# Stick-breaking attention with the values as the stationary operand and the weights streamed 256 wide

## The chip, the cores and the metric

The kernel runs on the 8 cores of one Trainium2 chip. Each core computes 128 of the 1024 tokens and needs nothing from the others. The metric is the device time of the slowest core in microseconds (us). Every core has five engines with a queue each, in order: TensorE (PE, with its weight loads as PEld), VectorE (DVE), ScalarE (ACT), GpSimd (POOL) and SyncE (SP), which here only issues DMAs. They meet through semaphores.

## The reference, cut to what matters

One decoder layer: a mixer (gMLP gating beside stick-breaking attention), cross-attention into 256 memory tokens, a squared-ReLU MLP. The parts that the change touches:

```python
# stick-breaking attention, 8 heads of 64, per block of 128 queries
z = einsum('bhtd,bhsd->bhts', qb, kb) * scale
log_a = log_sigmoid(z) + (total - cum)          # cum: cumsum of log_sigmoid(-z)
a = where(causal, exp(log_a), 0.0)
outs.append(einsum('bhts,bhsd->bhtd', a, vb))
...
b_out = head_rms(sb)                            # each head by its own rms
# cross-attention
k, v = split((mem_n @ w_ckv).reshape(b, m, 2, X_HEADS, X_HEAD_DIM))
scores = einsum('bshd,bmhd->bhsm', q, k) / sqrt(X_HEAD_DIM)
```

## The kernel before, in words

Every number of fp32 that goes into a product is kept as two fp32r tiles, hi (a rounded copy, made by ScalarE, L330 and L331) and lo (the rest, made by VectorE, L335 and L336). A product is three matmuls, hi by hi, hi by lo and lo by hi (`three`, L1189 to L1191). The weights come as 1 MB units by DMA on SP's queue, are rounded by ScalarE (L330) and their rest taken by VectorE (L376), and a unit's place in SBUF is loaded again when TensorE has used it.

The stage of the change works on eight heads, h = 0 to 7, one pass of a loop each, with the same loop written out on each of the engines. In pass h:

- **TensorE** turns the 8 blocks of 128x128 of head h's weights a (`turn_a`, L1195, when POOL has `weighed` them) into PSUM banks 0 and 1; forms the output of head h-1 (`attend`, L1324: 16 matmuls of 128 columns, a_T as stationary operand, hi and lo, and the values, 64 columns hi beside 64 lo, as the moving one, into 128 columns of bank 2); forms the logits of head h+3 (`logits`, L1265 to L1268) in banks 4 to 7, while there is such a head; and then does other work: `mem_keys` (24 matmuls of 256 columns, the keys of the memory, transposed) in passes 0, 1, 2, 5, 6 and 7, and `mix` (6 matmuls of 128 columns) in passes 3 and 4. After the loop come `mem_keys(7)`, `attend(7)`, and the product of the merged rows with the output weights (`rows_product`).
- **ScalarE** copies the memory keys of an earlier pass out of PSUM (`mem_keys_hi`), copies head h's turned weights (`a_hi`, two of 128x512, after `pv_done` h-1), does 1 - beta and beta of head h+2 (L639 and L645, two sigmoids of 128x1024), and rounds weight units in between (in pass 4 the two pieces of a unit stand between `a_hi` and the sigmoids).
- **VectorE** does `mem_keys_lo`, then `a_lo` (two of 128x512), then what other work the pass has, then the scan of head h+2 over the keys (L950). In pass 4 and after the loop `join_values` (L960, a reduction of 128x512 to 128x256) adds the hi and lo columns of four heads from bank 2 into the tile O (called gate_v in the rows, as they share an address).
- **POOL** multiplies beta by the scanned product (`weigh`, L519), which releases `turn_a` of that head.

The order of all queues is written out by hand. Tiles of the trace: beta and one_minus_beta are the sigmoids, a_T the turned weights, mem_keys_T the memory keys, w_raw, w_hi and w_lo the weight units, ps the PSUM.

Of the kernel before, what the change touches and what calls it, by code (L numbers as in the profile page):

```python
# [112 lines left out]

MEM_BANK = (3, 3, 3, 3, 4, 6, 7, 6) + (3, 2, 3, 2, 3, 6, 3, 3)


def bank_before(n):

    return max((m + 1 for m in range(n) if MEM_BANK[m] == MEM_BANK[n]), default=KC)

# [13 lines left out]
def build(nc, first, x_later, x_rows, x_own, mem_t, mem_rows, weights, small, w_spatial, v_gain, final_gain, y):  # L134
# [51 lines left out]
    WSP = at("w_spatial_masked", [P, GROUPS, P], F32, 120)  # L186
    GB = at("gate_gain", [P, HALF], F32, 122)
    WT = at("w_spatial_T", [P, 2, GROUPS, P], F32R, 124)
    SQO = at("attn_squares", [P, HALF], F32, 120)
# [67 lines left out]
    def sem(name):  # L257
# [28 lines left out]
    kv2_done, kv2_hi, kv2_lo = (sem("kv2_" + n) for n in ("done", "hi", "lo"))  # L286
    z_done, sig, scanned, weighed, t_done, at_hi, at_lo, pv_done, o_done = (
        sem(n) for n in ("z_done", "sig", "scanned", "weighed", "t_done", "at_hi", "at_lo", "pv_done", "o_done"))
    o_sq, o_summed, o_scaled = (sem("on_" + n) for n in ("sq", "summed", "scaled"))
# [127 lines left out]
    with block:  # L417
# [69 lines left out]
        def _(pool):  # L487
# [7 lines left out]
                               pattern=[[-1, P]], channel_multiplier=1).then_inc(made, 1)  # L495

# [55 lines left out]
        def _(act):  # L552
# [94 lines left out]
            def a_hi(h):  # L647
# [43 lines left out]
            for h in range(HEADS):  # L691
                if h < 4:
                    mem_keys_hi(h)
                a_hi(h)
                if h == 6:
                    act.wait_ge(gated, GROUPS)
                    nc.scalar.activation(SQG[:, :], U[:, :], ACT.Square).then_inc(a_sq, 1)
                if h >= 6:
                    mem_keys_hi(h - 2)
                if h == 4:  # L700
                    weights_hi(act, U_K2 + 3)
                if h + 2 < HEADS:
                    one_minus_betas(h + 2)
                    betas(h + 2)
                if h == 0:
                    act.wait_ge(gv_scaled, 1)
                    split_hi(VN[:, 0, :], GV[:, :]).then_inc(vn_hi, 1)
                if h == 1:
                    weights_hi(act, U_K2 + 2)
                if h == 5:  # L710
                    act.wait_ge(o_done, 1)
                    nc.scalar.activation(SQO[:, quarts[0]], O[:, quarts[0]], ACT.Square).then_inc(o_sq, 1)
                    weight_hi(act, U_V2[0], 0)
                if h == 6:
                    weight_hi(act, U_V2[0], 1)
                    weights_hi(act, U_OUT_A)
                if h == 7:
                    merged_hi(0)
                    weight_hi(act, U_OUT_A + 1, 0)
                    mem_keys_hi(6)  # L720
# [153 lines left out]
        def _(dve):  # L874
# [81 lines left out]

            def join_values(half):

                dve.wait_ge(pv_done, 4 * half + 4)
                nc.vector.tensor_reduce(O[:, quarts[half]].rearrange("p (h d) -> p h d", d=HD),  # L960
                                        PS[:, 2, :].rearrange("p (h a d) -> p h d a", a=2, d=HD), AX.X, ALU.add).then_inc(o_done, 1)

            def mem_keys_lo(f):
                dve.wait_ge(kv2_hi, f + 1)
                split_lo(K2T[:, 1, f, :], PS[:, MEM_BANK[f], quarts[0]], K2T[:, 0, f, :]).then_inc(kv2_lo, 1)

# [35 lines left out]
            def mem_values_lo(i):  # L1002
                h, mb = divmod(i, MB)
                dve.wait_ge(kv2_hi, KC + i + 1)
                split_lo(V2[:, 1, mb, tok(h, QUART)], PS[:, MEM_BANK[KC + i], quarts[0]], V2[:, 0, mb, tok(h, QUART)], RSM[:, mb:mb + 1]).then_inc(kv2_lo, 1)

            for h in range(HEADS):
                if h < 4:
                    mem_keys_lo(h)
                a_lo(h)  # L1010
                if h == 4:
                    join_values(0)
                if h == 6:
                    group_sum(SA, SQG[:, :], GROUPS, a_sq, 1, a_summed)
                if h >= 6:
                    mem_keys_lo(h - 2)
                if h == 1:
# [24 lines left out]
                if h == 7:  # L1042
                    weight_lo(dve, U_V2[0], 1)
                    merged_lo(0)
                    weight_lo(dve, U_OUT_A, 0)
                    mem_keys_lo(6)
# [3 lines left out]
            mem_keys_lo(7)  # L1050
            join_values(1)
            weight_lo(dve, U_OUT_A + 1, 1)
# [132 lines left out]
        def _(pe):  # L1185
# [141 lines left out]

            lo_half, hi_half = range(4), range(4, KC)

            def mem_keys(f):  # L1330

                if f == 0:
                    pe.wait_ge(u_gelu, 1)
                elif f == 4:

                    pe.wait_ge(sig, 2 * HEADS - 2)
                elif f in (5, 6):

                    pe.wait_ge(sig, 2 * HEADS)
                else:  # L1340
                    pe.wait_ge(kv2_lo, bank_before(f))
                for k in range(KC):
                    u = U_K2 + 2 * (f // 4) + k // 4
                    wait_unit(u, k % 4)
                    pe.wait_ge(m_lo, k + 1)
                    cols = tok(f % 4)
                    last = three(PS[:, MEM_BANK[f], quarts[0]], W_HI[PLACE[u]][:, k % 4, cols], W_LO[PLACE[u]][:, k % 4, cols],
                                 MEM_HI[:, k, :], MEM_LO[:, k, :], k == 0, k == KC - 1)
                    if f % 4 == 3 and k == 3:
                        last.then_inc(w_used, 1)  # L1350
                last.then_inc(kv2_done, 1)

            def mix(groups):

                pe.wait_ge(kv2_lo, 4)
                pe.wait_ge(vn_lo, 1)
# [5 lines left out]
            for h in range(HEADS):  # L1362
# [100 lines left out]

            pe.wait_ge(kv2_lo, KC)
            rows_product(rows_of(H1_T), h1_ready, 6, U_CQ, lo_half).then_inc(w_used, 1)
# [20 lines left out]
            def turn_probs(h):  # L1486
                pe.wait_ge(s_exp, h + 1)
                if h:
                    pe.wait_ge(pt_lo, h)
                else:  # L1490
                    pe.wait_ge(kv2_lo, KC + 4)
                turn(lambda mb: E[:, h, tok(mb)], 2, range(MB), range(MB)).then_inc(pt_turned, 1)

            def cross_attend(h):
                pe.wait_ge(pt_lo, h + 1)

                pe.wait_ge(kv2_lo, KC + (MB * h + MB if h else 6))
                if h == 1:
# [159 lines left out]
```

## Time and profile before

| | us |
|---|---|
| median of 3 runs | 338.27 (338.22 to 338.66) |
| the profiled execution | 339.06 |
| its span on the slowest core, core 6 | 337.1 |
| spans of the 8 cores | 333.5 to 337.1 |
| PE busy | 326.5 (97%) |
| DVE busy | 256.3 (76%) |
| ACT busy | 236.5 (70%) |
| POOL busy | 33.9 (10%) |

A row of the timeline gives the start of an instruction (or of a merged run of equal ones), the time to its end, the engine, the line, output and inputs, and in brackets how long the engine stood idle before it and who released it. Instructions on one engine overlap: the start of the next comes before the end of the last, so a cost on an engine's queue is read from start to start (the pitch), and a result is there at the end. The loop over heads takes the span from 120.9 to 165.5 us.

### The profile page before, as it was taken

To read this page: it belongs to the slowest core of one execution; us is meant where nothing else is said; L and a number is where in the kernel's file an instruction comes from. 1 tells how busy PE (TensorE), PEld (TensorE's weight loads), DVE (VectorE), ACT (ScalarE), POOL (GpSimd) and SP (SyncE) were. 2 spreads that over 40 slices of the span, in tenths; PEclk is the share of its full clock that TensorE was granted. 3 is DMA by queue.
4 is the path that set the end of the run, shared out by engine and by line. 5 is a ranking of instruction groups with operands and counts; after the bars stand their busy time and mean duration, and the time that the engine had idled before them with its cause. 6 is when DMAs were issued, how large, how long until landed. Compare 5 with 4: busy or idle time off the path is not lost.

```text
span 337.1 us, 4591 instructions; the slowest of 8 cores (333.5 to 337.1 us)
## 1 busy us (share of the span) xinstructions
PE 326.5 (97%) x1786; PEld 280.4 (83%) x1786; DVE 256.3 (76%) x297; ACT 236.5 (70%) x330; POOL 33.9 (10%) x39
## 2 busy tenths in 40 slices
PE   6999999999999999999999999999999999999993
PEld 5888888888888799999989988997788888887772
DVE  1773306997755997999969788879869987877794
ACT  4776824764857968586636788688789977877942
POOL 1000020000000352426010010000220000000000
PEclk9999999999999999999999999999999999999998
DMA  7999907124649330367369569969999999999921
GB/s 187 320 317 352 323 2 249 23 102 167 208 175 277 110 124 2 109 224 229 127 246 314 192 202 314 335 237 300 293 340 298 334 347 346 340 348 337 338 91 63
DMA packets 12405, 77.91 MB, mean 231 GB/s; under 512 B 1504, under 2 KB 1632, under 8 KB 3936
## 3 DMA queue, kind: packets, MB, share of 16 engines
q1 hardware_dynamic: 12096, 77.40, 69.5%
q8 instruction: 14, 0.23, 0.3%
q10 hardware_dynamic: 288, 0.22, 0.2%
q14 instruction: 7, 0.06, 0.1%
HBM read 77.09 MB, written 0.52 MB: 230 GB/s over the span
## 4 chain that ended last, share of the span: by engine, by line
PE 81%; DMA 9%; DVE 5%; ACT 3%; POOL 1%; issue 0%; POOLq 0%; ACTq 0%
PE ps L1189 23%; PE ps L1191 23%; PE ps L1190 23%; DMA w_raw<-weights 7%; PE ps L1195 5%; PE ps L1324 4%; DVE w_lo L376 3%; ACT w_hi L330 2%; DMA gains_and_bias<-small 1%; PE ps L1265 1%; PE ps L1266 1%; DVE one_minus_beta L950 1%; PE ps L1227 1%; POOL beta L519 1%; PE ps L1230 1%; PE ps L1233 0%
## 5 line engine op out<-in xcount | busy, mean ns | idle before, releaser
L376 DVE TENSOR_TENSOR w_lo<-w_raw,w_hi 128x1024 fp32r<-128x1024 f32 (+1 forms) x82 | 124.0, 1540 | 35.8 <-ACT w_hi L330 35.3
L330 ACT ACTIVATE w_hi<-w_raw 128x1024 fp32r<-128x1024 f32 (+1 forms) x82 | 104.3, 1310 | 25.4 <-DMA w_raw<-weights 25.4
L1189 PE MATMUL ps<-w_hi,h_T 128*128 128x512 f32 x80 | 32.3, 404 | 0.6 <-DVE h_T L336 0.5
L1189 PE MATMUL ps<-w_hi,xT_hi 128*128 128x512 f32 x80 | 31.6, 394 | 0.0
L1191 PE MATMUL ps<-w_hi,h_T 128*128 128x512 f32 x80 | 31.3, 391 | 0.0
L1190 PE MATMUL ps<-w_lo,h_T 128*128 128x512 f32 x80 | 31.2, 390 | 0.0
L1191 PE MATMUL ps<-w_hi,xT_lo 128*128 128x512 f32 x80 | 31.2, 390 | 0.0
L1190 PE MATMUL ps<-w_lo,xT_hi 128*128 128x512 f32 x80 | 31.2, 390 | 0.0
L1189 PE MATMUL ps<-w_hi,ff_hidden_T 128*128 128x512 f32 (+1 forms) x68 | 26.0, 383 | 0.5 <-DVE w_lo L376 0.4
L1191 PE MATMUL ps<-w_hi,ff_hidden_T 128*128 128x512 f32 (+1 forms) x68 | 25.7, 378 | 0.0
L1190 PE MATMUL ps<-w_lo,ff_hidden_T 128*128 128x512 f32 (+1 forms) x68 | 25.6, 377 | 0.0
L1191 PE MATMUL ps<-xT_hi,w_lo 128*128 128x512 f32 x60 | 23.3, 389 | 0.0
L1189 PE MATMUL ps<-xT_hi,w_hi 128*128 128x512 f32 x60 | 23.3, 389 | 0.0
L1190 PE MATMUL ps<-xT_lo,w_hi 128*128 128x512 f32 x60 | 23.3, 389 | 0.0
L330 ACT ACTIVATE keys_T<-keys_scaled 64x512 fp32r<-64x512 f32 x16 | 10.1, 630 | 15.4 <-DVE keys_scaled L903 15.3
L950 DVE TENSOR_TENSOR_SCAN one_minus_beta<-one_minus_beta 128x1024 f32<-128x1024 f32 x8 | 19.5, 2449 | 1.5 <-ACT one_minus_beta L639 1.5
L1189 PEld LDWEIGHTS ps<-w_hi,h_T 128*128 128x128 f32 x80 | 15.0, 188 | 4.4 <-DVE h_T L336 0.9
L519 POOL TENSOR_TENSOR beta<-beta,one_minus_beta 128x1023 f32<-128x1023 f32 x8 | 16.5, 2061 | 21.9 <-DVE one_minus_beta L950 21.9
L1189 PE MATMUL ps<-memT_hi,w_hi 128*128 128x256 f32 x64 | 18.6, 291 | 0.0
L1189 PE MATMUL ps<-w_hi,memT_hi 128*128 128x256 f32 x64 | 18.5, 289 | 0.0
L1191 PE MATMUL ps<-w_hi,memT_lo 128*128 128x256 f32 x64 | 18.1, 283 | 0.0
L1191 PE MATMUL ps<-memT_hi,w_lo 128*128 128x256 f32 x64 | 18.1, 283 | 0.0
(220 smaller groups left out, 743.9 us busy)
## 6 DMA issues: line engine op xcount, KB each, us to landing
w_raw<-weights SPq DMA_DIRECT2D x53, 1024.0 KB, 11.0
w_ahead<-weights SPq DMA_DIRECT2D x5, 1024.0 KB, 11.8
x_rows<-x_rows SPq DMA_DIRECT2D x4, 1024.0 KB, 19.9
x_and_key_weights<-first SPq DMA_DIRECT2D x7, 512.0 KB, 10.0
x_later<-x_later SPq DMA_DIRECT2D x4, 512.0 KB, 15.3
w_raw_A<-weights SPq DMA_DIRECT2D x1, 1024.0 KB, 6.3
w_raw_B<-weights SPq DMA_DIRECT2D x1, 1024.0 KB, 9.9
memT<-mem_t SPq DMA_DIRECT2D x1, 1024.0 KB, 10.7
```

The lines of the kernel that those rows point to most:

```text
L330: return nc.scalar.activation(out, src, ACT.Copy)
L376: dve.tensor_tensor(piece(W_LO, u, j), raw_piece(u, j), f32(piece(W_HI, u, j)), ALU.subtract).then_inc(w_lo, 1)
L519: pool.tensor_tensor(BETA[h % 3][:, 0:SEQ - 1], BETA[h % 3][:, 0:SEQ - 1], M[h % 2][:, 1:SEQ], ALU.mult).then_inc(weighed, 1)
L950: nc.vector.tensor_tensor_scan(m, m, m, 1.0, ALU.mult, ALU.bypass).then_inc(scanned, 1)
L1189: mm(out, s_hi, m_hi, start=first, stop=False)
L1190: mm(out, s_hi, m_lo, start=False, stop=False)
L1191: return mm(out, s_lo, m_hi, start=False, stop=last)
L1195: last = nc.tensor.transpose(PS[:, bank, tok(q)], chunk(k), ident[:, :])
L1227: mm(PS[:, f, :], W_HI[0][:, 0, tok(f)], X_HI[:, 0:4, 0, :], start=True, stop=False)
L1230: mm(PS[:, f, :], W_HI[0][:, 0, tok(f)], X_LO[:, 0:4, 0, :], start=False, stop=False)
L1265: mm(out, Q_HI[:, odd, f, :], KT[:, f, odd, halves[half]], start=True, stop=False)
L1324: last = mm(PS[:, 2, tok(h % 4)], A_T[h % 2][:, part, tok(tb)], V[:, tb, h, :], start=tb == 0 and part == 0, stop=tb == TB - 1 and part == 1)
```

## The change

1. `attend`: the values of 128 keys (64 columns hi, 64 lo) are the stationary operand, and a_T, hi and lo side by side, streams past, 256 columns. 8 matmuls in place of 16. The result has the 64 dimensions twice (by value hi and value lo) on the partitions, and the tokens twice (by weight hi and lo) on the columns: 128x256 in the left half of bank 2. Each head uses the same place, so `attend(h)` waits for the copy of head h-1.
2. ScalarE copies that out (`head_parts`, 128x256 of fp32, one per head).
3. `fold`: two matmuls with fp32 operands (not fp32r), each with 128x128 of the copy as the stationary operand and PAIR, two 64x64 identities one above the other, as the moving one, 64 columns; they add up the four parts and give 64 columns of tokens by dimensions in the right half of bank 2. It waits for the copy of `head_parts`.
4. ScalarE copies four heads' rows at a time into O (`copy_heads`); VectorE's `join_values` is gone.
5. The memory keys leave PSUM two f at a time: four copies of 128x512 on ScalarE and four subtractions on VectorE, where there were eight and eight of 128x256; their banks change to suit.
6. POOL makes PAIR once at the start (one 128x64 addition).

```diff
-MEM_BANK = (3, 3, 3, 3, 4, 6, 7, 6) + (3, 2, 3, 2, 3, 6, 3, 3)
+MEM_BANK = (3, 3, 3, 3, 4, 4, 6, 6) + (3, 2, 3, 2, 3, 6, 3, 3)
...
+            pool.wait_ge(made, 5)
+            pool.tensor_tensor(PAIR[:, :], ident[:, 0:HD], ident[:, HD:P], ALU.add).then_inc(made, 1)
...
+            def head_parts(h):
+                act.wait_ge(pv_done, h + 1)
+                if h == 0:
+
+                    act.wait_ge(wide_turned, 3)
+                    act.wait_ge(gv_gained, 1)
+                elif h >= 2:
+                    act.wait_ge(folded, h - 1)
+                nc.scalar.activation(XO[h % 2][:, :, :], blocks(PS[:, 2, quarts[0]]), ACT.Copy).then_inc(xo_done, 1)
+
+            def copy_heads(half):
+                act.wait_ge(folded, 4 * half + 4)
+                nc.scalar.activation(O[:, quarts[half]], PS[:, 2, quarts[1]], ACT.Copy).then_inc(o_done, 1)
+
             def mem_keys_hi(f):
-                act.wait_ge(kv2_done, f + 1)
-                split_hi(K2T[:, 0, f, :], PS[:, MEM_BANK[f], quarts[0]]).then_inc(kv2_hi, 1)
+                act.wait_ge(kv2_done, f + 2)
+                split_hi(K2T[:, 0, f:f + 2, :], blocks(PS[:, MEM_BANK[f], :], N_MEM)).then_inc(kv2_hi, 1)
...
             for h in range(HEADS):
-                if h < 4:
-                    mem_keys_hi(h)
+                if h in (1, 3):
+                    mem_keys_hi(h - 1)
                 a_hi(h)
+                if h >= 1:
+                    head_parts(h - 1)
...
-                if h >= 6:
-                    mem_keys_hi(h - 2)
                 if h == 4:
                     weights_hi(act, U_K2 + 3)
                 if h + 2 < HEADS:
                     one_minus_betas(h + 2)
                     betas(h + 2)
+                if h == 4:
+                    copy_heads(0)
...
-            mem_keys_hi(7)
+            mem_keys_hi(6)
+            head_parts(7)
+            copy_heads(1)
...
-            def join_values(half):
-
-                dve.wait_ge(pv_done, 4 * half + 4)
-                nc.vector.tensor_reduce(O[:, quarts[half]].rearrange("p (h d) -> p h d", d=HD),
-                                        PS[:, 2, :].rearrange("p (h a d) -> p h d a", a=2, d=HD), AX.X, ALU.add).then_inc(o_done, 1)
...
             for h in range(HEADS):
-                if h < 4:
-                    mem_keys_lo(h)
+                if h in (1, 3):
+                    mem_keys_lo(h - 1)
                 a_lo(h)
-                if h == 4:
-                    join_values(0)
...
                 if h == 0:
                     pe.wait_ge(rows_copied, 3)
-                elif h == 4:
+                else:
+                    pe.wait_ge(xo_done, h)
+                if h == 4:
                     pe.wait_ge(o_done, 1)
                 for tb in range(TB):
-                    for part in range(2):
-                        last = mm(PS[:, 2, tok(h % 4)], A_T[h % 2][:, part, tok(tb)], V[:, tb, h, :],
-                                  start=tb == 0 and part == 0, stop=tb == TB - 1 and part == 1)
+                    last = mm(blocks(PS[:, 2, quarts[0]]), V[:, tb, h, :], A_T[h % 2][:, :, tok(tb)], start=tb == 0, stop=tb == TB - 1)
                 last.then_inc(pv_done, 1)
+
+            def fold(h):
+
+                pe.wait_ge(xo_done, h + 1)
+                if h == 0:
+                    pe.wait_ge(made, 6)
+                out = PS[:, 2, QUART + HD * (h % 4):QUART + HD * (h % 4) + HD]
+                mm(out, XO[h % 2][:, 0, :], PAIR[:, :], start=True, stop=False)
+                mm(out, XO[h % 2][:, 1, :], PAIR[:, :], start=False, stop=True).then_inc(folded, 1)
...
                 if h + 3 < HEADS:
                     logits(h + 3)
+                    if h >= 1:
+                        fold(h - 1)
...
+                if h + 3 >= HEADS:
+                    fold(h - 1)
                 if h == 7:
                     pe.wait_ge(a_scaled, 1)
-                    pe.wait_ge(kv2_lo, 5)
                     turn(lambda g: U[:, tok(g)], 3, range(4), range(4)).then_inc(mt_turned, 1)
...
-            rows_product(merged, merged_ready, 4, U_OUT_A, lo_half).then_inc(w_used, 1)
+            pe.wait_ge(kv2_lo, mem_count(4))
+            rows_product(merged, merged_ready, 4, U_OUT_A, lo_half, lambda: fold(7)).then_inc(w_used, 1)
```

So TensorE's pass h is: turn_a(h), attend(h-1), logits(h+3), fold(h-1), other work, for h = 1 to 4; and turn_a(h), attend(h-1), fold(h-1), other work, for h = 5 to 7. fold(7) stands in the middle of the first product with the output weights. The other lines of the diff count the memory keys' semaphores by pairs.

## Rows read from the trace of the kernel before

**Rows 1.** The page: busy time and share of each engine.

```profile
PE 326.5 (97%) x1786; PEld 280.4 (83%) x1786; DVE 256.3 (76%) x297; ACT 236.5 (70%) x330; POOL 33.9 (10%) x39
```

**Rows 2.** Stretch 143 to 150: us, then busy PE, PEld, DVE, ACT, POOL, clock, DMA.

```profile
143.00:150.00 7.00, 7.00 (x62) 6.82 (x61) 6.87 (x7) 5.67 (x9) 2.01 (x1) 1.00 0.62 198
```

**Rows 3.** Timeline of PE, pass 1 and the start of pass 2.

```profile
126.14 1.04 PE L1195 MATMUL ps<-identity,beta 128*128 128x128 f32 x8
126.93 1.98 PE L1324 MATMUL ps<-values,a_T 128*128 128x128 f32 x16
128.75 0.45 PE L1265 MATMUL ps<-keys_T,q_T_hi 128*128 128x512 f32 x1
...
129.78 0.33 PE L1189 MATMUL ps<-memT_hi,w_hi 128*128 128x256 f32 x1
...
132.71 1.04 PE L1195 MATMUL ps<-identity,beta 128*128 128x128 f32 x8
```

**Rows 4.** Timeline of PE, starts of passes 3, 4, 6 and 7, and the end.

```profile
139.28 1.04 PE L1195 MATMUL ps<-identity,beta 128*128 128x128 f32 x8
...
143.61 1.06 PE L1195 MATMUL ps<-identity,beta 128*128 128x128 f32 x8
...
153.78 1.09 PE L1195 MATMUL ps<-identity,beta 128*128 128x128 f32 x8
...
159.38 1.03 PE L1195 MATMUL ps<-identity,beta 128*128 128x128 f32 x8
...
161.99 0.62 PE L1195 MATMUL ps<-identity,u_gated 128*128 128x128 f32 x4
...
168.42 1.90 PE L1324 MATMUL ps<-values,a_T 128*128 128x128 f32 x16
170.16 0.44 PE L1189 MATMUL ps<-w_hi,gated_T 128*128 128x512 f32 x1
```

**Rows 5.** Timeline of DVE, passes 1 to 4.

```profile
132.13 1.23 DVE L376 TENSOR_TENSOR w_lo<-w_raw,w_hi 128x1024 fp32r<-128x1024 f32 x1 [1.37 <-ACT w_hi L330]
...
138.64 2.28 DVE L950 TENSOR_TENSOR_SCAN one_minus_beta<-one_minus_beta 128x1024 f32<-128x1024 f32 x1
140.84 0.39 DVE L335 TENSOR_TENSOR mem_keys_T<-ps,mem_keys_T 128x256 fp32r<-128x256 f32 x1
141.16 1.27 DVE L335 TENSOR_TENSOR a_T<-ps,a_T 128x512 fp32r<-128x512 f32 x2
...
146.45 0.69 DVE L960 TENSOR_REDUCE gate_v<-ps 128x256 f32<-128x512 f32 x1
147.06 2.38 DVE L376 TENSOR_TENSOR w_lo<-w_raw,w_hi 128x1024 fp32r<-128x1024 f32 x2
149.36 2.28 DVE L950 TENSOR_TENSOR_SCAN one_minus_beta<-one_minus_beta 128x1024 f32<-128x1024 f32 x1
```

**Rows 6.** Timeline of POOL, head 6's weights.

```profile
151.72 2.01 POOL L519 TENSOR_TENSOR beta<-beta,one_minus_beta 128x1023 f32<-128x1023 f32 x1 [4.49 <-DVE one_minus_beta L950]
```

**Rows 7.** Timeline of ACT, pass 1, and passes 4 to 5.

```profile
127.98 0.36 ACT L330 ACTIVATE mem_keys_T<-ps 128x256 fp32r<-128x256 f32 x1
128.25 1.08 ACT L330 ACTIVATE a_T<-ps 128x512 fp32r<-128x512 f32 x2
129.20 1.04 ACT L639 ACTIVATE one_minus_beta<-ps 128x1024 f32<-128x1024 f32 x1
...
144.33 1.09 ACT L330 ACTIVATE a_T<-ps 128x512 fp32r<-128x512 f32 x2 [1.43 <-PE ps L1195]
145.31 2.01 ACT L330 ACTIVATE w_hi<-w_raw 128x1024 fp32r<-128x1024 f32 x2
147.20 1.03 ACT L639 ACTIVATE one_minus_beta<-ps 128x1024 f32<-128x1024 f32 x1
148.11 1.04 ACT L645 ACTIVATE beta<-ps 128x1024 f32<-128x1024 f32 x1
149.01 1.11 ACT L330 ACTIVATE a_T<-ps 128x512 fp32r<-128x512 f32 x2
```

**Rows 8.** Timeline of SP: the loads issued after the loop.

```profile
168.61 7.60 SPq L444 DMA_DIRECT2D w_raw<-weights  x4
```

More of the change, by code:

```diff
@@ L110, with mem_count @@
 TOKEN_BANK = {"V0": 0, "V1": 1, "V2": 2, "V3": 3, "Q": 0, "V4": 2, "U": 3, "V5": 0, "V6": 1, "GV": 2, "V7": 0}
-MEM_BANK = (3, 3, 3, 3, 4, 6, 7, 6) + (3, 2, 3, 2, 3, 6, 3, 3)
+MEM_BANK = (3, 3, 3, 3, 4, 4, 6, 6) + (3, 2, 3, 2, 3, 6, 3, 3)
+def mem_count(n):
+    return n // 2 + 1 if n < KC else KC // 2 + n - KC + 1
 def bank_before(n):
-    return max((m + 1 for m in range(n) if MEM_BANK[m] == MEM_BANK[n]), default=KC)
+    return max((mem_count(m) for m in range(KC, n) if MEM_BANK[m] == MEM_BANK[n]), default=mem_count(KC - 1))
 def score_bank(h):
@@ L187, in build @@
     GB = at("gate_gain", [P, HALF], F32, 122)
+    XO = [at(f"head_parts{i}", [P, 2, P], F32, 122 + i) for i in range(2)]
     WT = at("w_spatial_T", [P, 2, GROUPS, P], F32R, 124)
@@ L214, in build @@
     ident_r = misc("identity_r", [P, P], F32R)
+    PAIR = misc("identity_pair", [P, HD])
     h_at = misc_at[0]
@@ L286, in build @@
     kv2_done, kv2_hi, kv2_lo = (sem("kv2_" + n) for n in ("done", "hi", "lo"))
-    z_done, sig, scanned, weighed, t_done, at_hi, at_lo, pv_done, o_done = (
-        sem(n) for n in ("z_done", "sig", "scanned", "weighed", "t_done", "at_hi", "at_lo", "pv_done", "o_done"))
+    z_done, sig, scanned, weighed, t_done, at_hi, at_lo, pv_done, xo_done, folded, o_done = (
+        sem(n) for n in ("z_done", "sig", "scanned", "weighed", "t_done", "at_hi", "at_lo", "pv_done", "xo_done", "folded", "o_done"))
     o_sq, o_summed, o_scaled = (sem("on_" + n) for n in ("sq", "summed", "scaled"))
@@ L719, in _ @@
                     weight_hi(act, U_OUT_A + 1, 0)
-                    mem_keys_hi(6)
+                    mem_keys_hi(4)
                     merged_hi(1)
                     weight_hi(act, U_OUT_A + 1, 1)
-            mem_keys_hi(7)
+            mem_keys_hi(6)
+            head_parts(7)
+            copy_heads(1)
             act.wait_ge(o_done, 2)
@@ L955, in a_lo @@
                     split_lo(A_T[h % 2][:, 1, halves[b]], PS[:, b, :], A_T[h % 2][:, 0, halves[b]]).then_inc(at_lo, 1)
-            def join_values(half):
-                dve.wait_ge(pv_done, 4 * half + 4)
-                nc.vector.tensor_reduce(O[:, quarts[half]].rearrange("p (h d) -> p h d", d=HD),
-                                        PS[:, 2, :].rearrange("p (h a d) -> p h d a", a=2, d=HD), AX.X, ALU.add).then_inc(o_done, 1)
             def mem_keys_lo(f):
-                dve.wait_ge(kv2_hi, f + 1)
-                split_lo(K2T[:, 1, f, :], PS[:, MEM_BANK[f], quarts[0]], K2T[:, 0, f, :]).then_inc(kv2_lo, 1)
+                dve.wait_ge(kv2_hi, mem_count(f))
+                split_lo(K2T[:, 1, f:f + 2, :], blocks(PS[:, MEM_BANK[f], :], N_MEM), K2T[:, 0, f:f + 2, :]).then_inc(kv2_lo, 1)
             def group_sum(out, sq, n, before, count, done):
@@ L1045, in _ @@
                     weight_lo(dve, U_OUT_A, 0)
-                    mem_keys_lo(6)
+                    mem_keys_lo(4)
                     merged_lo(1)
@@ L1049, in _ @@
             weight_lo(dve, U_OUT_A + 1, 0)
-            mem_keys_lo(7)
-            join_values(1)
+            mem_keys_lo(6)
             weight_lo(dve, U_OUT_A + 1, 1)
@@ L1336, in mem_keys @@
                     pe.wait_ge(sig, 2 * HEADS - 2)
-                elif f in (5, 6):
+                elif f == 6:
                     pe.wait_ge(sig, 2 * HEADS)
-                else:
-                    pe.wait_ge(kv2_lo, bank_before(f))
+                elif f == 2:
+                    pe.wait_ge(kv2_lo, mem_count(0))
                 for k in range(KC):
@@ L1346, in mem_keys @@
                     cols = tok(f % 4)
-                    last = three(PS[:, MEM_BANK[f], quarts[0]], W_HI[PLACE[u]][:, k % 4, cols], W_LO[PLACE[u]][:, k % 4, cols],
+                    last = three(PS[:, MEM_BANK[f], quarts[f % 2]], W_HI[PLACE[u]][:, k % 4, cols], W_LO[PLACE[u]][:, k % 4, cols],
                                  MEM_HI[:, k, :], MEM_LO[:, k, :], k == 0, k == KC - 1)
@@ L1353, in mix @@
             def mix(groups):
-                pe.wait_ge(kv2_lo, 4)
+                pe.wait_ge(kv2_lo, mem_count(2))
                 pe.wait_ge(vn_lo, 1)
@@ L1461, in h1_ready @@
                 return r1.lo, k + 1
-            pe.wait_ge(kv2_lo, KC)
+            pe.wait_ge(kv2_lo, mem_count(KC - 1))
             rows_product(rows_of(H1_T), h1_ready, 6, U_CQ, lo_half).then_inc(w_used, 1)
@@ L1490, in turn_probs @@
                 else:
-                    pe.wait_ge(kv2_lo, KC + 4)
+                    pe.wait_ge(kv2_lo, mem_count(KC + 3))
                 turn(lambda mb: E[:, h, tok(mb)], 2, range(MB), range(MB)).then_inc(pt_turned, 1)
@@ L1495, in cross_attend @@
                 pe.wait_ge(pt_lo, h + 1)
-                pe.wait_ge(kv2_lo, KC + (MB * h + MB if h else 6))
+                pe.wait_ge(kv2_lo, mem_count(KC + (MB * h + 1 if h else 5)))
                 if h == 1:
```

4 lines of the change are left out of this document (1 added, 3 removed).

## The prediction

> **What bounds the kernel now.** I read the page's busy shares first: TensorE is at 97% [rows 1], so a change that takes work off it looks like time won. Then the windows over the loop of heads: in the stretch from 143 to 150 us TensorE is busy for all 7.00 us, but VectorE for 6.87 of them too [rows 2]. Two full engines in one stage mean that each may be the one that sets the pace, so the third view is the timeline, engine by engine, and in it the start of each pass on TensorE. I call T1 to T7 the starts of turn_a: 126.14 and 132.71 for passes 1 and 2 [rows 3], 139.28, 143.61, 153.78 and 159.38 for passes 3, 4, 6 and 7 [rows 4].
>
> What releases T6? VectorE's queue in pass 4 is join (146.45), two weight pieces (147.06), scan of head 6 (149.36, next start 2.2 later) [rows 5]; POOL then works from 151.72 to 153.73 [rows 6], and T6 is 153.78. So TensorE came to T6 just when POOL let it go: up to there VectorE, fed by ScalarE, is as tight as TensorE, and a faster `attend` alone gains little. From T6 on there is no more scan to wait for, and TensorE alone counts. After the loop everything hangs on TensorE: the next loads are issued at 168.61, just after the last memory keys [rows 8], so later stages move with it.
>
> **Part 1, attend.** 16 matmuls of 128 columns take 128.75 - 126.93 = 1.82 us, 0.114 each. 24 matmuls of 256 columns, each with its own weight load, take 132.71 - 129.78 = 2.93, 0.122 each [rows 3]. Eight of these, at 0.12, are 0.96. Saved: **0.86 per head**. The stationary and moving operands only change places, so I take the 256-wide row as it is.
>
> **Part 2, fold.** No matmul of plain fp32 that multiplies is in the trace, so its cost F (both matmuls of a head) is bounded. From below: two instructions at the 0.12 of the 256-wide row, 0.24; nothing excludes a little less, but turning a block also costs (126.93 - 126.14)/8 = 0.10 [rows 3]. From above: eight times the 0.114 of the narrow row, 0.91, as if each fold matmul went as four. I take **0.5**: this kernel itself gets full precision by sending hi and lo separately, and with an exact 0/1 partner that is two instructions per matmul, four per fold, 0.46 by the narrow row, and a little for the first weight load, which has nothing to hide under after a wait. That is nearer to the narrow row, which is what a 64-column matmul with 128 columns of weights is most like.
>
> The trace shows 0.12 for each fp32r matmul of 256 columns [rows 3]. The Trainium skill, "FP8 and Floating Point Precision", TensorE Precision Notes, says that true FP32 takes four passes through the array; that speaks against this change, and an estimate by it, with a weight load per pass, would put a fold at 0.9 and the difference at +3.5.
>
> **Part 3, the wait in front of fold.** attend(h-1) is issued by 1.75 after the pass's start (0.79 + 0.96); its last result is out some 0.16 later (1.98 against 1.82 in rows 3), so `head_parts` starts at 1.95. A 128x256 copy takes 0.36 to its end and 0.27 of the queue [rows 7]; with 0.38 and 0.07 for the semaphore, fold can start at T + 2.40. In passes 2 to 4 the logits (129.78 - 128.75 = 1.03) lie in between and cover it: TensorE gets there at 2.78. In passes 6 and 7 nothing covers it: **0.65 of idling each**. In pass 1 a_hi is late: it starts at 128.25 [rows 7]. The memory-key subtraction that leaves VectorE ahead of it (0.32, [rows 5]) and the wider copy ahead of it (0.2) nearly cancel, so 128.15; plus 0.96, 0.38, 0.07: fold(0) starts at 129.56, where TensorE was ready at 128.92.
>
> **Part 4, ScalarE's queue in passes 4 and 5.** This is where most is lost. a_hi(5) starts at 149.01, straight after beta [rows 7]: ScalarE has no gap from 144.33 on. Into this queue go head_parts(3) after a_hi(4), and copy_heads(0) after beta. By pitch: head_parts(3) starts at T4 + 1.95, then 0.27, two weight pieces 1.89, the sigmoids 0.91 and 0.90, copy_heads 0.27, a_hi(5) 0.96, head_parts(4) 0.38, semaphore 0.07: fold(4) starts at T4 + 7.60. TensorE is ready for it at T4 + 3.47 + F + 1.75, that is 5.72 for F = 0.5: **nearly 1.9 of waiting**. Behind fold(4) stands mem_keys(4), 2.93, and then T6.
>
> The join's removal (0.61 of VectorE's queue, [rows 5]) buys nothing: the weight pieces behind it wait for ScalarE's rounding, which head_parts(3) now holds back as much. VectorE's own bound for T6 comes to T4 + 10.15, ahead of what follows.
>
> **The sum**, times on the profiled execution's clock:
> - T2 = 129.56 + F + 2.93. T3 = T2 + 5.71 + F (6.57 less 0.86). T4 = T3 + 3.47 + F (4.33 less 0.86). So T4 = 141.67 + 3F; not before about 142.9, when head 4's scan (138.64, some 0.2 earlier now, [rows 5]) and POOL are through.
> - T6 = T4 + 7.60 + F + 2.93 = T4 + 10.53 + F.
> - T7 = T6 + 2.40 + F + 2.93 = T6 + 5.33 + F.
> - The turn of the gated rows (161.99 before) comes at T7 + 2.40 + F; from it to attend(7) is 6.43 as before (168.42 - 161.99, [rows 4]); attend(7) 0.96; fold(7) F, inside the first product, with its copy hidden by two steps of it.
>
> Together 167.32 + 7F, against 170.16 before [rows 4]: **the difference is 7F - 2.84 us**, nought at F = 0.41. For F = 0.5 it is **+0.66**.
>
> Edits at nothing: the pairing of the memory keys saves ScalarE and VectorE some 0.1 to 0.3 per pair, in passes where they aren't what is late, or is counted above; if ScalarE is later than I think in pass 3, its pair sits ahead of a_hi(3) and costs 0.2. PAIR is made at the start, where POOL waits anyway. The last heads' square sum is ready about 1.2 us later than before after attend(7), but the weight unit behind it comes from a load issued at 168.61 [rows 8], so it has over 1 us in hand.
>
> The profiled execution took 339.06 (337.1 span and 1.96 around it), 0.79 above the median of 338.27. The sum is a difference, so I add it to the median: **338.9 us**.
>
> **The rivals.**
> - *A cheap fold* (F = 0.24): T4 is held at 142.9 by the scan. The sum is -1.16 + 0.51 = -0.65, 337.6. For it: nothing in the trace shows a narrow matmul above 0.12. Against it: every product at full precision in the trace is made of three instructions (L1189 to L1191), not one. Chance 0.22.
> - *A dear fold* (F = 0.9, eight weight loads of 0.114): +3.46, 341.7. The mechanism is that each fold matmul goes through the array four times with new weights each time; the page named above has the four passes. No row speaks against it. It decides from F = 0.65 up. Chance 0.24.
> - *TensorE sets the pace throughout, on the other side*: if ScalarE's two extra copies are taken up without fold waiting for them (a_hi and head_parts shorter or earlier than their pitch says), each head gives 0.86 - F: 8 x 0.36 = 2.9 us, 335.4; with the cheap fold 5.0, 333.3. For it: 97% [rows 1], and before T6 only 0.05 between POOL and TensorE. Against it: ScalarE has no gap in front of a_hi(5) [rows 7], and nothing lies between attend and fold in passes 5 to 7. It decides if the waits before fold add up to under 1 us. Chance 0.13.
> - *The wide attend isn't faster*: if a matmul of 256 columns made of two separate blocks of 128 takes twice the narrow row, 0.86 comes back some six times on the path: +5.8, 344. Against it: the 256-wide rows. Chance 0.03.
>
> My forecast has 0.38. A measurement of this kernel can tell about 0.2%, 0.68 us, from no change. The forecast's own spread, -0.1 to +1.6, lies about half within that and half above it; the cheap fold is mostly within and partly below; dear fold and slow attend are slower; the third rival is faster, and some of the cheap fold with it: faster 0.22, same 0.30, slower 0.48. The range takes in the cheap fold with 0.6 to spare and the dear one: 337.0 to 341.8; likeliest case alone 338.2 to 339.9.
>
> **What would show it.** In the changed kernel: attend's rows at 0.12 from start to start; fold's, and from the last of them to the next start on TensorE, F. T2 at about 133.0, T4 at 143.2, T6 at 154.2, T7 at 160.0. ScalarE without a gap from head_parts(3) to head_parts(4), and TensorE idle before fold(4) by over 1 us, released by ScalarE, and by 0.65 in passes 6 and 7. The product with the output weights beginning at about 170.3, with a fold inside. I am wrong if TensorE doesn't idle before fold, if the first product starts before 169, or if F is outside 0.24 to 0.91.

## The result, and the profile after

The changed kernel takes 1.0074 times as long as the kernel before (95% interval 1.0051 to 1.0096), +2.5 us on 338.27; a second measurement gave 1.0075 (1.0045 to 1.0105). Its profiled execution took 342.22 us, with a span of 339.9 on core 6, beside 339.06 and 337.1 before. The forecast was +0.66 us. The sign held; the size didn't, by almost a factor of four. The time, some 340.8, lies inside the range of 337.0 to 341.8, but above the 338.2 to 339.9 of the forecast's own case: the range reached so far up for a dear fold, which didn't come, so it was luck that it held. The change is well under 2%, and clear of the noise. In some executions the cores of one die or both run at a lower clock for a long stretch and the time is 2 to 12% longer; every ratio here leaves these out.

The busy shares say next to nothing of it. The page of the changed kernel, against [rows 1]:

```profile
PE 325.9 (96%) x1754; PEld 278.1 (82%) x1754; DVE 255.4 (75%) x291; ACT 239.8 (71%) x336; POOL 34.3 (10%) x40
```

The starts of the passes do. This is the timeline of PE of the changed kernel, core 6; L1209 turns, L1339 is attend, L1348 the first matmul of a fold. The starts of passes 1, 2, 3, 4, 6 and 7 answer to those in [rows 3, 4]; pass 5 starts at 145.68:

```profile
124.28 1.04 PE L1209 MATMUL ps<-identity,beta 128*128 128x128 f32 x8
125.07 1.19 PE L1339 MATMUL ps<-a_T,values 128*128 128x256 f32 x8
...
127.78 0.43 PE L1348 MATMUL ps<-identity_pair,head_parts 128*128 128x64 f32 x2 [0.53 <-ACT head_parts L673]
...
131.19 1.03 PE L1209 MATMUL ps<-identity,beta 128*128 128x128 f32 x8
...
134.00 0.38 PE L1348 MATMUL ps<-identity_pair,head_parts 128*128 128x64 f32 x2
134.22 0.39 PE L1349 MATMUL ps<-identity_pair,head_parts 128*128 128x64 f32 x2
134.41 0.36 PE L1203 MATMUL ps<-memT_hi,w_hi 128*128 128x256 f32 x1
...
137.36 1.04 PE L1209 MATMUL ps<-identity,beta 128*128 128x128 f32 x8
...
141.45 1.09 PE L1209 MATMUL ps<-identity,beta 128*128 128x128 f32 x8
...
145.68 1.09 PE L1209 MATMUL ps<-identity,beta 128*128 128x128 f32 x8
148.06 2.03 PE L1339 MATMUL ps<-a_T,values 128*128 128x256 f32 x8 [1.28 <-ACT gate_v L677]
150.56 0.69 PE L1348 MATMUL ps<-identity_pair,head_parts 128*128 128x64 f32 x2 [0.47 <-ACT head_parts L673]
151.43 0.56 PE L1203 MATMUL ps<-memT_hi,w_hi 128*128 128x256 f32 x1
...
155.92 1.04 PE L1209 MATMUL ps<-identity,beta 128*128 128x128 f32 x8
...
161.79 1.04 PE L1209 MATMUL ps<-identity,beta 128*128 128x128 f32 x8
```

What is to be seen: eight attend matmuls take 126.10 - 125.07 = 1.03 with the step to the logits (126.10 is their start), and a fold 134.41 - 134.00 = 0.41. Passes 4 and 5 together take 155.92 - 141.45 = 14.47, where they took 10.17 before and the forecast had 11.03. In pass 5 TensorE stands idle for 1.28 before attend of head 4, and what follows is slow: eight matmuls in 2.03 instead of 1.19, and mem_keys in 4.49 (151.43 to 155.92) instead of 2.9.

The windows of the same core, with the columns of [rows 2], show why; the third number from the end is the granted clock of TensorE:

```profile
145.00:147.00 2.00, 1.70 (x14) 1.32 (x13) 2.00 (x2) 2.00 (x3) 0.63 (x1) 1.00 0.63 160
147.00:149.00 2.00, 0.94 (x4) 0.97 (x5) 2.00 (x2) 1.89 (x4) 0.00 (x0) 0.77 0.90 365
149.00:151.00 2.00, 1.53 (x8) 1.23 (x7) 2.00 (x3) 0.88 (x2) 0.88 (x1) 0.50 1.02 348
151.00:153.00 2.00, 2.00 (x11) 2.00 (x11) 1.77 (x2) 2.00 (x4) 1.12 (x1) 0.50 0.95 287
153.00:155.00 2.00, 2.00 (x12) 2.00 (x11) 2.00 (x5) 0.59 (x1) 0.65 (x1) 0.52 0.54 152
155.00:157.00 2.00, 2.00 (x19) 2.00 (x19) 0.61 (x3) 0.39 (x1) 1.83 (x3) 1.00 0.00 0
```

After the idling TensorE runs at 0.50, which is 1.2 GHz, up to about 154.9, and then at 1.00, 2.4 GHz, again. The Trainium skill, "TensorE: Matmul & The Clock Gate", section "What's actually happening", has these two levels and says that activity is what releases the higher one; the windows agree, with 0.50 and 1.00 and mixtures only in windows that hold both.

Who holds attend up is in the timeline of ACT of the changed kernel, core 6, against [rows 7]; L673 is head_parts, L677 copy_heads:

```profile
142.21 1.09 ACT L337 ACTIVATE a_T<-ps 128x512 fp32r<-128x512 f32 x2 [0.61 <-PE ps L1209]
143.54 0.38 ACT L673 ACTIVATE head_parts<-ps 128x256 f32<-128x256 f32 x1 [0.24 <-PE ps L1339]
143.82 2.00 ACT L337 ACTIVATE w_hi<-w_raw 128x1024 fp32r<-128x1024 f32 x2
145.71 1.01 ACT L646 ACTIVATE one_minus_beta<-ps 128x1024 f32<-128x1024 f32 x1
146.62 1.02 ACT L652 ACTIVATE beta<-ps 128x1024 f32<-128x1024 f32 x1
147.52 0.39 ACT L677 ACTIVATE gate_v<-ps 128x256 f32<-128x256 f32 x1
147.78 1.10 ACT L337 ACTIVATE a_T<-ps 128x512 fp32r<-128x512 f32 x2
150.12 0.38 ACT L673 ACTIVATE head_parts<-ps 128x256 f32<-128x256 f32 x1 [1.24 <-PE ps L1339]
```

attend(4) waits for `o_done`, as before. But before, VectorE's join (146.45, [rows 5]) set it, ahead of pass 5; now copy_heads(0) sets it, and stands behind two weight pieces and two sigmoids. It ends at 147.91, and attend(4) starts at 148.06. Then head_parts(4), which ScalarE could have done at 148.74 (147.78 + 0.96), waits for attend(4) until 150.12.

T4 and T5 are held as well, by POOL, as VectorE and POOL show on the same core. The first row is from the kernel before, core 6, the others from the changed kernel:

```profile
136.99 1.73 DVE L376 TENSOR_TENSOR w_lo<-w_raw,w_hi 128x1024 fp32r<-128x1024 f32 x1
...
135.06 2.06 DVE L383 TENSOR_TENSOR w_lo<-w_raw,w_hi 128x1024 fp32r<-128x1024 f32 x1
137.04 2.28 DVE L975 TENSOR_TENSOR_SCAN one_minus_beta<-one_minus_beta 128x1024 f32<-128x1024 f32 x1
...
139.40 2.00 POOL L526 TENSOR_TENSOR beta<-beta,one_minus_beta 128x1023 f32<-128x1023 f32 x1 [3.36 <-DVE one_minus_beta L975]
143.62 2.00 POOL L526 TENSOR_TENSOR beta<-beta,one_minus_beta 128x1023 f32<-128x1023 f32 x1 [2.22 <-DVE one_minus_beta L975]
```

POOL is through at 141.40 and 145.62, and turn_a starts at 141.45 and 145.68. In the kernel before, T4 and T5 came 0.62 and 0.73 after POOL. The scan of head 4 starts 12.76 after T1 (137.04 - 124.28), where the forecast had 12.30; the weight piece in front of it takes 1.98 to the next start, against 1.65 before.

The eight cores agree to 0.03 us on every pass but for passes 4 and 5 (and core 5's pass 1, 0.3 shorter). Worked out from the starts of turn_a on each core's timeline of PE (us; the last column runs from T1 to the first product with the output weights, and has fold(7), 0.43, added where there is one):

| kernel, core | T1 to T2 | T2 to T3 | T3 to T4 | T4 to T6 | T6 to T7 | T7 to product | T1 to product |
|---|---|---|---|---|---|---|---|
| before, all 8 | 6.57 | 6.57 | 4.33 | 10.17 | 5.60 | 10.78 | 44.01 |
| forecast, F = 0.5 | 6.85 | 6.21 | 3.97 | 11.03 | 5.83 | 10.29 | 44.68 |
| after, 6 cores | 6.92 | 6.17 | 4.09 | 11.69 | 5.87 | 10.32 | 45.48 |
| after, core 3 | 6.90 | 6.18 | 4.07 | 13.20 | 5.88 | 10.32 | 46.98 |
| after, core 6 | 6.91 | 6.17 | 4.09 | 14.47 | 5.87 | 10.31 | 48.25 |

So the change costs 1.47 us on a core at full clock, and 2.97 and 4.24 on the two whose clock fell; the kernel takes as long as its slowest core. How much of the total this makes depends on which cores are hit, as the stretch from the first product to the end varies by 2 to 2.5 us between cores (165.0 to 166.9 before, 165.3 to 167.8 after). Here core 6 took 339.9, and without its fall the slowest would have been core 0 with 337.6: an estimate of 2.3 us for this execution.

### The profile page after: what moved, and what is told of

Its sections match the earlier page's. It is cut to its first block, busy times and chain, and to the rows that moved or that the text cites. A ratio compares the mean times of both kernels' runs of the same rounds, so it can differ in the third digit from the quotient of the medians.

```text
span 339.9 us, 4541 instructions; the slowest of 8 cores (335.1 to 339.9 us)
## 1 busy us (share of the span) xinstructions
PE 325.9 (96%) x1754; PEld 278.1 (82%) x1754; DVE 255.4 (75%) x291; ACT 239.8 (71%) x336; POOL 34.3 (10%) x40
## 4 chain that ended last, share of the span: by engine, by line
PE 70%; DVE 11%; DMA 11%; ACT 5%; issue 1%; SPq 0%; POOLq 0%; POOL 0%; ACTq 0%
PE ps L1203 21%; PE ps L1205 21%; PE ps L1204 21%; DMA w_raw<-weights 9%; DVE w_lo L383 5%; PE ps L1209 4%; ACT w_hi L337 2%; DVE one_minus_beta L975 2%; DMA x_and_key_weights<-first 2%; PE ps L1339 2%; DVE memT_lo L343 1%; PE ps L1348 1%; ACT a_T L337 1%; ACT one_minus_beta L646 0%; PE ps L1349 0%
## 5 line engine op out<-in xcount | busy, mean ns | idle before, releaser
L1203 PE MATMUL ps<-memT_hi,w_hi 128*128 128x256 f32 x64 | 19.5, 305 | 0.0
L1204 PE MATMUL ps<-memT_lo,w_hi 128*128 128x256 f32 x64 | 18.7, 293 | 0.0
```

The source lines that it names most:

```text
L1203: mm(out, s_hi, m_hi, start=first, stop=False)
L1204: mm(out, s_hi, m_lo, start=False, stop=False)
```

## The experiments

**The changed kernel again**, as the measure.

> The changed kernel once more, as the measure for its neighbours on one chip. Theory A (attend of head 4 waits for copy_heads(0), which stands behind two sigmoids on ScalarE; on some cores TensorE's granted clock then falls to half for 3 to 6 us): ratio to the kernel before 1.007, at least one core with a mean clock of 0.987 to 0.992 in most runs, pass 4's start to pass 6's start 11.7 us on cores at full clock and 13 to 14.5 on the others. Rival B (the clock falls by itself, in the kernel before as well): the kernel before shows such cores as often.

Ratio 1.0075. Passes as above on all cores; T4 to T6 11.68 on six, 13.21 on core 5 and 14.46 on core 4, which has the longest span, 340.2; the next is core 1 with 338.9, at full clock in the loop, so that here the falls cost 1.3 us at the most. The kernel before, profiled once more on another chip:

> The kernel before once more, for how often a core's clock falls in it. Theory A: none falls between 140 and 170 us, passes as before on all eight cores (T4 to T6 10.16 us). Rival B: one or two cores of eight fall there as in the changed kernel.

T4 to T6 was 10.16 to 10.20 on all eight cores, with a clock of 1.00 from 20 to 330 us. So rival B falls for this place. But two cores had a mean clock of 0.992 and 0.993, and the windows show where: near the start. This is the kernel before, b0_before, core 1:

```profile
8.00:12.00 4.00, 2.15 (x9) 1.43 (x8) 2.48 (x4) 2.50 (x5) 0.00 (x0) 0.94 0.99 306
12.00:16.00 4.00, 4.00 (x13) 3.15 (x12) 3.12 (x6) 3.52 (x6) 0.00 (x0) 0.63 0.97 330
```

There TensorE stood idle for 1.85 us of 8 to 12, and then had 0.63. One or two of eight cores show this in the profiled executions of a0, e1, e3, e7, e8 and e10 as well, and are 1 to 4 us late at T1. The kernel before has it too, and it makes a core's mean clock a bad witness for the loop.

**copy_heads(0) early.** The one wait that the forecast lacked, shortened by its place in the queue:

```diff
                 if h == 4:
                     weights_hi(act, U_K2 + 3)
+                    copy_heads(0)
                 if h + 2 < HEADS:
                     one_minus_betas(h + 2)
                     betas(h + 2)
-                if h == 4:
-                    copy_heads(0)
```

> copy_heads(0) stands ahead of the two sigmoids of pass 4, nothing else changes. Theory A: attend of head 4 starts with the end of its turn_a, with no idling; pass 4's start to pass 6's start is 11.0 us (as the prediction had it) in place of 11.7 to 14.5, no core's mean clock is under 0.993, ratio 1.002 (1.000 to 1.004). Rival B (the low clock comes from the change at large, from the short fold matmuls or from the idling before the folds, not from this wait): still a core at 0.987 to 0.992 in most runs, ratio 1.005 or more.

Timeline of PE, core 0, from pass 5 on:

```profile
146.68 1.09 PE L1208 MATMUL ps<-identity,beta 128*128 128x128 f32 x8
147.53 1.20 PE L1338 MATMUL ps<-a_T,values 128*128 128x256 f32 x8
150.21 0.43 PE L1347 MATMUL ps<-identity_pair,head_parts 128*128 128x64 f32 x2 [1.49 <-ACT head_parts L673]
...
153.62 1.04 PE L1208 MATMUL ps<-identity,beta 128*128 128x128 f32 x8
```

attend(4) follows its turn, and the wait stands where the forecast had it, in front of fold(4): 1.49 idle, which is 1.64 counted from issue as the forecast's 1.9 was. T4 to T6 is 11.17 to 11.20 on all cores (forecast 11.03), no clock falls in the loop. T1 to product with fold(7) is 44.98, +0.97. The ratio of 1.0056 (1.0024 to 1.0088) is above what I expected, though its interval holds the 1.003 that +0.97 us gives. It doesn't differ clearly from the changed kernel's 1.0075 (1.0045 to 1.0105), so what the clock costs in the total isn't shown by the ratios; the passes show it. Two cores of the profiled execution were slow at the start (0.990 each), so the expectation on the mean clock failed. Compared by passes, the wait is worth 0.51 us at full clock: 0.26 of it is more idling (1.28 + 0.47 against 1.49), the rest the overlap of attend with the end of the turn, which is lost. attend(4) writes into the PSUM bank that copy_heads(0) reads, in its other half; the first to write over what is read there is fold(4). A version in which only fold(4) waits wasn't tried.

**The wait made longer.**

```diff
             def copy_heads(half):
                 act.wait_ge(folded, 4 * half + 4)
+                if half == 0:
+                    for i in range(3):
+                        if i:
+                            act.wait_ge(extra, i)
+                        nc.scalar.activation(SQO[:, quarts[0]], PS[:, 2, quarts[1]], ACT.Copy).then_inc(extra, 1)
+                    act.wait_ge(extra, 3)
```

> Three more copies of the same 128x256 ahead of copy_heads(0), into a tile that is written again later, each waiting for the one before, some 1.3 us in all. Theory A: attend of head 4 idles 2.6 us in place of 1.28; pass 4's start to pass 6's start is 13.0 us on cores at full clock; more than two cores of eight fall to half clock and these take 1.5 to 3 us more; ratio 1.011 to 1.018. Rival B: two cores fall as before, ratio 1.011 at the most. Rival C (the wait is covered, the time is lost elsewhere): ratio stays 1.007.

Ratio 1.0168 (1.0126 to 1.0211). Timeline of PE, core 0:

```profile
146.53 1.09 PE L1216 MATMUL ps<-identity,beta 128*128 128x128 f32 x8
150.16 2.05 PE L1346 MATMUL ps<-a_T,values 128*128 128x256 f32 x8 [2.54 <-ACT gate_v L684]
```

All eight cores fell to half clock, and T4 to T6 is 15.56 to 15.71 on each. The wait grew by 1.26, the passes by 4.0 against the six undisturbed cores. Over the timed runs on this chip, cores with a mean clock under 0.9925 (the fall at the start counts in it too) were 4 of 176 before, 15 of 48 in the changed kernel, 4 of 40 with copy_heads(0) early, 11 of 96 in e3 and 32 of 32 here. That is the dose and the answer: 1.28 us of idling there took the clock of two cores of eight (twice, and in e4, below, of three), 2.54 took all eight, 1.49 in another place of the same pass (e1) none. Why e1 and e3 have more such cores than the kernel before stays open; in their profiled executions the only falls are at the start.

**Folds behind the other work.** With copy_heads(0) early, each fold(h - 1) stands after mem_keys or mix:

```diff
                 if h + 3 < HEADS:
                     logits(h + 3)
-                    if h >= 1:
-                        fold(h - 1)
...
-                if h + 3 >= HEADS:
-                    fold(h - 1)
...
                     mem_keys(h + 1 if h < 3 else h - 1)
+                if h >= 1:
+                    fold(h - 1)
```

> copy_heads(0) early as in e1, and each fold stands behind the other work of its pass (the memory keys or the mixing), so that head_parts has 0.7 to 2.9 us of cover. Theory A with the forecast's waits: no idling before any fold; pass 1 shorter by 0.6, pass 4's start to pass 6's start 10.2 to 10.4 us, by VectorE's scan of head 6; passes 6 and 7 shorter by 0.65 each; ratio 0.998 (0.995 to 1.001). Rival D (the folds' own work and ScalarE's longer queue cost the time, not the waits before folds): ratio 1.001 or more, as in e1.

Ratio 1.0016 (0.9993 to 1.0039), a little above what theory A gave and at rival D's edge. By passes (6.34, 6.14, 4.69, 10.73, 5.16, 10.58; T1 to product with fold(7) 44.07) the waits before folds did go: pass 1 shorter by 0.58, pass 6 by 0.71. But T7 to product rose from 10.31 to 10.58, as TensorE now idles 0.77 for VectorE's u_gated in pass 7, T3 to T4 rose to 4.69, and T4 to T6 stopped at 10.73, not 10.3. TensorE, core 2:

```profile
153.47 1.09 PE L1208 MATMUL ps<-identity,beta 128*128 128x128 f32 x8 [0.67 <-POOL beta L526]
```

and VectorE on the same core in pass 4, against [rows 5]:

```profile
144.75 1.26 DVE L342 TENSOR_TENSOR a_T<-ps,a_T 128x512 fp32r<-128x512 f32 x2
146.19 2.94 DVE L383 TENSOR_TENSOR w_lo<-w_raw,w_hi 128x1024 fp32r<-128x1024 f32 x2 [0.18 <-ACT w_hi L337]
149.05 2.28 DVE L974 TENSOR_TENSOR_SCAN one_minus_beta<-one_minus_beta 128x1024 f32<-128x1024 f32 x1
```

The two weight pieces, which took 2.38 behind the join, now begin while POOL multiplies (144.91 to 146.91) and take 2.94; they do in the changed kernel too. So the join's removal bought nothing, as the forecast said, for one reason more than it gave.

**Scans first**, in e3 and in the kernel before. On VectorE the scan goes ahead of the weight pieces in passes 1, 2 and 4; on ScalarE the sigmoids go ahead of the two pieces in pass 4, in e7 with copy_heads(0) between. The part on VectorE:

```diff
-                if h in (1, 2):
-                    weight_lo(dve, U_K2 + 2, h - 1)
-                if h == 4:
-                    weights_lo(dve, U_K2 + 3)
...
                 if h + 2 < HEADS:
                     scan(h + 2)
+                if h in (1, 2):
+                    weight_lo(dve, U_K2 + 2, h - 1)
+                if h == 4:
+                    weights_lo(dve, U_K2 + 3)
```

> e3 (copy early, folds behind the other work) with the scans and sigmoids ahead of the weight pieces that stood in front of them in passes 1, 2 and 4. Theory A (in e3 VectorE's queue in front of the scans holds the starts of passes 4 and 6, TensorE has nothing else to wait for): pass 3 takes 3.9 us in place of 4.69, passes 4 and 5 together 9.1 to 9.5 in place of 10.73, from pass 1's start to the first product 41.3 to 42.2 in place of 43.63 (before: 44.01); ratio 0.993 to 0.996. Rival E (the weight pieces, now later, are what is late next, in pass 5): passes 4 and 5 take 10.3 or more, ratio 0.999 or more.

> The kernel before, without the change, with the same move of scans and sigmoids. Theory A: there TensorE's own work fills every pass, so only the 0.2 us in front of pass 6 go: 43.8 us from pass 1's start to the first product in place of 44.01, ratio 0.999 (0.997 to 1.001). Rival F (the order alone would have given it): 42.5 or less, ratio 0.996 or less.

In e7 pass 3 took the expected 3.94, but rival E was right about passes 4 and 5, 11.28: the pieces, beside POOL, took 4.14, and mem_keys(4) waited 1.96 for them; on cores 0, 6 and 7 the clock then fell. Ratio 1.0002 (0.9981 to 1.0024). In the kernel before, the same move made it worse, 44.67 in place of 44.01 and 1.0023 (1.0000 to 1.0047), where I had expected 43.8: passes 1 to 3 unchanged to 0.01, as TensorE fills them, and pass 5 longer by 0.5, for the same late pieces (4.14 here too, and a wait of 0.49 before mem_keys(4)).

**One piece before the scan, one behind**, on e3, with passes 1 and 2 as in e7. The part on ScalarE against e3; VectorE follows it, one piece ahead of the scan and one behind:

```diff
                 if h == 4:
-                    weights_hi(act, U_K2 + 3)
-                    copy_heads(0)
+                    weight_hi(act, U_K2 + 3, 0)
                 if h + 2 < HEADS:
                     one_minus_betas(h + 2)
+                    if h == 4:
+                        copy_heads(0)
                     betas(h + 2)
+                if h == 4:
+                    weight_hi(act, U_K2 + 3, 1)
```

> As e3, with the scans ahead of the weight pieces in passes 1 and 2, and in pass 4 the first piece of the unit ahead of scan and sigmoids, the second behind them (in e7 both stood behind, took 4.14 us beside POOL's multiplication, and mem_keys(4) waited 1.96 us for them). Theory A (VectorE's order in front of T4 and T6 holds e3): pass 3 3.94, passes 4 and 5 together 9.8 to 10.3, from pass 1's start to the first product 42.0 to 42.6; no core at half clock if the wait for the second piece stays under 1.2 us; ratio 0.995 to 0.998. Rival E (the second piece is again late by as much): passes 4 and 5 10.7 or more, 43.0 or more, ratio 0.999 or more.

Ratio **0.9955** (0.9913 to 0.9997), so just clear of no change; T1 to product 42.28 as expected, with fold(7) 42.71, 1.30 below the kernel before; T4 to T6 10.12. All that TensorE waited for from 125 to 172 us on core 2:

```profile
PE ps L1213 <- DVE u_gated L995: 0.8, 1, 0.8
PE ps L1213 <- POOL beta L526: 0.5, 1, 0.5
PE ps L1207 <- DVE w_lo L383: 0.2, 1, 0.2
```

This order wasn't run on the kernel before. There TensorE idles less than 0.2 us anywhere from 125 to 170 us, so that little could come from the order alone; e8, with both pieces behind, gave none.

**The first piece in pass 3 already.**

> As e9, but the first piece of the unit is rounded in pass 3, behind its sigmoids and its scan, and the second in pass 4 ahead of sigmoids and scan. Theory A: pass 3 3.94, passes 4 and 5 together 9.3 to 9.9, from pass 1's start to the first product 41.6 to 42.3, ratio 0.994 to 0.997. Rival H (the unit has not landed in pass 3, and ScalarE waits for it ahead of a_hi(4)): pass 4 longer than 3.94 or passes 4 and 5 at 10.5 or more.

On e9, with the pieces moved forward and copy_heads(0) ahead of the sigmoids. Rival H, on half of the cores: T4 to T6 10.12 on four and 11.55 on the other four, on which ScalarE waited 0.5 to 1.5 for the load. On core 0 ScalarE waited for the unit's load ahead of a_hi(4), which then came at 145.33:

```profile
144.37 1.06 ACT L337 ACTIVATE w_hi<-w_raw 128x1024 fp32r<-128x1024 f32 x1 [0.47 <-DMA w_raw<-weights]
```

Ratio 0.9987 (0.9943 to 1.0031). Nothing gained over e9 even where the unit had landed.

**The parts by themselves.** The pairs of memory keys on the kernel before (attend, bank 2 and join left as they were):

> The kernel before with one part of the change, the memory keys leaving PSUM in pairs; attend, bank 2 and the join as before. Theory A (this part is covered): all passes as before, from pass 1's start to the first product 43.9 to 44.1 us in place of 44.01. Rival G (the wider copy ahead of a_hi in passes 1 and 3 costs): 44.3 or more.

43.99 to 44.03 on all cores: in the kernel before, where TensorE fills every pass, this part is covered to 0.02 us. In the changed kernel, where ScalarE is late in pass 1, it wasn't run by itself. And the fold at lower precision, the copied parts rounded to fp32r before they are added:

```diff
-    XO = [at(f"head_parts{i}", [P, 2, P], F32, 122 + i) for i in range(2)]
+    XO = [at(f"head_parts{i}", [P, 2, P], F32R, 122 + i) for i in range(2)]
...
-    PAIR = misc("identity_pair", [P, HD])
+    PAIR = misc("identity_pair", [P, HD], F32R)
```

> The changed kernel with the copied parts and the pair of identities as fp32r in place of fp32, so that each fold matmul takes one pass and the four parts are rounded before they are added. Theory: a fold matmul is one row in place of two, a fold takes 0.22 us in place of 0.41, pass 2 is 6.0 in place of 6.18, and from pass 1's start to the first product 43.9 on cores at full clock in place of 45.05. Rival (a fold's cost is the wait and the refilling, not the passes): a fold takes 0.35 or more.

Timeline of PE, core 0, the whole of fold(1) and the start of mem_keys:

```profile
135.03 0.24 PE L1348 MATMUL ps<-identity_pair,head_parts 128*128 128x64 f32 x1
135.11 0.28 PE L1349 MATMUL ps<-identity_pair,head_parts 128*128 128x64 f32 x1
135.22 0.36 PE L1203 MATMUL ps<-memT_hi,w_hi 128*128 128x256 f32 x1
```

One row per matmul in place of two, and pass 2 took 5.96 in place of 6.17: a fold costs 0.21 less, so some 0.2 in place of 0.41. T1 to product was 44.39 (without fold(7), against 45.05 after), 0.66 less where I expected 1.15, since pass 3 went up to 4.52: VectorE's scan and POOL hold T4, the floor that the forecast had at 142.9. T1 to T4 is 17.16, against 17.18 with the slower fold, so that the cost of the first three folds didn't count in the changed kernel. Three cores fell to half clock here too (T4 to T6 12.96 to 14.20).

## Why the prediction was wrong

- **Part 1, attend: right.** 0.86 saved was forecast; pass 2 with F = 0.41 gives 6.57 - 6.17 + 0.41 = 0.81 (0.79 by attend's own rows, 1.82 less 1.03).
- **Part 2, fold: right in kind and near in size**, 0.41 for 0.5, and 0.47 behind a wait. Each fold matmul is two rows with two weight loads, as I had argued from hi and lo. The estimate from the four passes that the Trainium skill's page "FP8 and Floating Point Precision" states in TensorE Precision Notes, with a weight load each, was 0.9; the measurement decides against it, with two loads per matmul and 0.41 in all. Rivals "cheap" and "dear" both fall.
- **Part 3, the wait before fold: right in kind.** T6 to T7 5.87 for 5.83, T7 to product 10.32 for 10.29, T1 to T2 6.92 for 6.85; e3 took the waits away and gave them back at the expected size in passes 1 and 6.
- **Part 4, ScalarE's queue in passes 4 and 5: here is the step that failed.** It put copy_heads(0) at 0.27 of the queue and named who stands behind it on ScalarE, but not who waits for it: attend(4), by `o_done`. So the idling came ahead of attend(4), 1.28 us of it, and its sign "ScalarE without a gap from head_parts(3) to head_parts(4)" failed too, as ScalarE stood idle for 1.24 before head_parts(4). The diff changes who sets that semaphore, and keeps the wait in a line that looks untouched. The wait moved the idling forward and cost 0.51 on every core (e1 against the changed kernel).
- **What came of that idling was not in the forecast at all**: the clock. 1.5 to 2.8 us more on two cores of eight, and the slowest core is the time. At full clock the change costs 1.47 in the loop; that the rest up to about 2.5 is the clock is an estimate from the two profiled executions, in which it lengthens the slowest core by 2.3 and 1.3 us. That the clock falls by the wait is shown by e1 and e2, and by the kernel before, which has neither. Why two cores and not the other six stays open: their passes up to T5 are alike to 0.03 us.
- **The sum came nearer than its terms.** With the measured F = 0.41 it gives nought, not the +0.97 of e1, which has only the waits that the forecast had. An F taken 0.09 too high, seven times, stood in for steps that came out longer: T4, 17.18 after T1 where the forecast's floor is 16.76 (142.9 - 126.14), as the weight piece in front of head 4's scan took longer; T4 to T6, 11.18 for 10.94; pass 6 and what follows, 0.13 each. That part of the agreement is luck.
- **The sum's floor**: the scans and POOL set T4 and T5 in the changed kernel, as told above. VectorE's bound for T6, "T4 + 10.15", came as 10.73 in e3, since the pieces ran beside POOL; in the changed kernel T6 comes over 1 us after POOL.
- **The rival on the other side**, TensorE alone setting the pace, falls: in every version with folds where they were, TensorE idled before them. Part of its 2.9 us is there, though: e9 gets 1.30.

## What to carry to other kernels

When an edit changes who signals a semaphore, list everyone who waits for it, also where the waiting line is unchanged, and place the new signaller in its own queue. A short wait of TensorE can cost more than itself, by the clock, and only on some cores (1.28 us of idling, and up to 2.8 more); look at every core's passes before explaining the slowest. After work is taken off the busiest engine, the next one's order has to be redone for it to show: the same change cost 0.7% as it stood and, reordered, came out 0.45% ahead (0.03 to 0.87%).

## What the runs showed of the hardware

- Granted clock against idling of TensorE in pass 5, between the turn and the end of mem_keys: 1.28 + 0.47 us, two cores of eight in each of two profiled executions, and three of eight in e4, where 0.3 of idling comes ahead; 2.54 + 0.47, eight of eight; 1.96 inside mem_keys (e7), three of eight; 1.49 (e1), none. Half clock then lasted 3 to 7 us.
- VectorE and POOL at the same time: two weight pieces of 128x1024 took 2.38 us where they met POOL little [rows 5], 2.94 where the first met its multiplication, and 4.14 with POOL busy beside most of them (e7), when POOL's own multiplication took 2.90 in place of 2.00.
- A matmul of 64 columns with fp32 operands takes two rows, 0.2 us, and one row, 0.1 us, with fp32r (fold(1) in the changed kernel and in e4).
